# State-space loop of a hybrid decoder step: the real part of the turned products is added by TensorE in PSUM, the imaginary part is subtracted and scanned by VectorE meanwhile

## The chip, the cores and the metric

The kernel runs on one core of one Trainium2 chip. The metric is the device time of one execution in microseconds (us). Engines are named PE (TensorE), DVE (VectorE), ACT (ScalarE), POOL (GpSimd) and SP (SyncE, which issues transfers).

## The reference

One inference step of two layers for 256 prompt tokens and 8 x 4 sample tokens, 2048 channels wide. Layer 0 mixes tokens with a diagonal complex state-space model (S5), layer 1 with a gated linear recurrence; each is followed by a mixer that gathers rows of two tables of experts for every token. The change touches only the S5 mixer, whose core is:

```python
bu_re = jnp.einsum("btgc,gpc->btgp", u, bb_re)
bu_im = jnp.einsum("btgc,gpc->btgp", u, bb_im)
...
_, _, s_re, s_im = lax.associative_scan(_s5_combine, (a_re, a_im, bu_re, bu_im), axis=1)
y = (jnp.einsum("btgp,gcp->btgc", s_re, c_re.astype(jnp.float32))
     - jnp.einsum("btgp,gcp->btgc", s_im, c_im.astype(jnp.float32)))
```

The state s[t] = a s[t-1] + bu[t] is complex, with a = decay x exp(i phi). The kernel takes the turn out of the recurrence: bu is multiplied by exp(-i phi t), scanned with the real decay alone, and turned back by exp(i phi t).

## The kernel before

After the first normalisation the prompt goes through 16 tiles of 128 channels (k = 0 to 15; 8 groups of 16 channels, 64 states each, laid out as 4 quarters q of 128 states x 256 tokens, so a tile of one part is 128 x 1024). Each engine has its own program, written out by hand in order, and counts in semaphores which step of which tile is done. Nothing is reordered: an engine that waits holds back all that stands behind.

In the order of the data, for tile k:

- POOL: `discrete_b` scales the input matrices (L463 to L469, counts `s5_bx`), one tile ahead. `sample_states` runs the four sample tokens through the recurrence, 5 small instructions a token (L484 to L491, counts `s5_bsd`); it waits for `s5_bsc`, ACT's copy of the sample inputs. `diagonal` (L451) and a copy (L500) follow.
- PE: `s5_in_part` turns the two matrices (L763), waits for ACT's copy of them (`s5_btc`), for the spread inputs (`s5_ux`) and until DVE has read the PSUM banks 0 to 3 (`s5_bur`), and fills these banks with the real (0, 1) and imaginary (2, 3) part of bu (L770), bank 4 with that of the sample tokens (L772); it counts `s5_bu`. `s5_out_part(k - 1)` (L783 to L795) multiplies the states of the tile before with the output matrices; it waits for DVE's products (`s5_p`) and for POOL's sample states (`s5_bsd`), and counts `s5_y`. `gate_sums` (L803) adds a part of the gate product of an earlier tile.
- ACT, in tile k: `tables(k + 1)` makes sine and cosine of the next tile (L921 to L925) from the fractions that DVE made (`s5_f`); then the copy of the sample inputs of tile k (L955, counts `s5_bsc`), `spread_u(k + 1)` (L935), `matrices(k + 1)` (L944, counts `s5_btc`), `turns(k + 2)` (L914, L915, counts `s5_prod`), `gelu_y(k - 1)` (L929) and `negative_c` (L940).
- DVE, in tile k: `fractions(k + 1)` (L1289, counts `s5_f`), two tiny instructions for the final states (L1328, L1329), four products of bu with cosine and sine out of PSUM (L1303 to L1306), the sum (L1308) and the difference (L1309) that make the turned real and imaginary part, eight scans of 256 tokens (L1313: four real, four imaginary), and four products that turn back (L1319 to L1322, counts `s5_p`), which wait for `s5_y`.
- SP loads matrices b and c two tiles ahead.

After tile 15 come the rest of the gate product and the expert mixers; all of it waits for the last tile.

Of the kernel before, what the change touches and what calls it, by code (L numbers as in the profile page):

```python
# [199 lines left out]
def hybrid_step(nc, x, norms, slabs, keys, chan, s5_vec, s5_bc, s5_h0, lru_in, u0, v0, u1, v1,  # L200
                y_out, ys_out, s5p_out, s5s_out, lru_out):
    experts_u, experts_v = [u0, u1], [v0, v1]
    with ExitStack() as ctx:
# [3 lines left out]
        def sem(name):  # L207
            return ctx.enter_context(nc.semaphore(name))
# [129 lines left out]
        s5_bsc, s5_bsd, s5_prod, s5_f = sem("s5_bsc"), sem("s5_bsd"), sem("s5_prod"), sem("s5_f")  # L338
        s5_tab, s5_p, s5_y, s5_yg = sem("s5_tab"), sem("s5_p"), sem("s5_y"), sem("s5_yg")
        s5_sf, stores = sem("s5_sf"), sem("stores")  # L340
        y_stored, pool_go = sem("y_stored"), sem("pool_go")
        lru_xc = sem("lru_xc")
        gate_mm, lru_sp, lru_a = sem("gate_mm"), sem("lru_sp"), sem("lru_a")
# [227 lines left out]
        def _(pe):  # L571
# [185 lines left out]
            def s5_in_part(i, h):  # L757
# [15 lines left out]
                                          start=True, stop=True)  # L773
                mm.then_inc(s5_bu, 1)

            def s5_out_part(k, h):

                pe.wait_ge(s5_dd, k + 1)
# [32 lines left out]
            for bank in (6, 7):  # L811
                nc.tensor.matmul(ps[:, bank, :], zeros[:], W[:, 0, 0:BANK], start=True, stop=False, skip_group_check=True)
            s5_in_part(0, 0)
            s5_in_part(0, 1)
            s5_out_part(0, 0)
            for i in range(1, KT // 2):
                for h in range(2):
                    s5_in_part(i, h)
                    s5_out_part(2 * i + (h - 1), 1 - h)
                    gate_sums(2 * i + (h - 2))  # L820
            s5_out_part(KT - 1, 1)
            gate_sums(KT - 2)
# [375 lines left out]
        def _(dve):  # L1198
# [5 lines left out]
            def settle(ins):  # L1204

                ins.then_inc(vstep, 1)
                dve.wait_ge(vstep, st.next())
# [78 lines left out]
            def fractions(k1, plus=PRY):  # L1286

                dve.wait_ge(s5_prod, k1 + 1)
                V.scalar_tensor_tensor(PRD, plus, ROUND, PRD, ALU.subtract, ALU.subtract).then_inc(s5_f, 1)  # L1289

            def s5_tile(i, h, first=False, last=False):
                k = 2 * i + h
                if not last:
                    fractions(k + 1)
                if not first:
                    final_states(k - 1)
                dve.wait_ge(s5_bu, k + 1)
                dve.wait_ge(s5_tab, k + 1)
                re = ps[:, 0:2, :].rearrange("p b (q t) -> p (b q) t", q=2)
                im = ps[:, 2:4, :].rearrange("p b (q t) -> p (b q) t", q=2)  # L1300
                cos, sin = COS[:, h], SIN[:, h]

                V.tensor_tensor(M[0], re, cos, ALU.mult)  # L1303
                V.tensor_tensor(M[1], im, sin, ALU.mult)
                V.tensor_tensor(M[2], im, cos, ALU.mult)
                V.tensor_tensor(M[3], re, sin, ALU.mult).then_inc(s5_bur, 1)  # L1306
                dve.wait_ge(s5_bur, k + 1)
                V.tensor_tensor(M[0], M[0], M[1], ALU.add)  # L1308
                settle(V.tensor_tensor(M[2], M[2], M[3], ALU.subtract))  # L1309

                for src, dst in ((M[0], M[1]), (M[2], M[3])):
                    for q in range(QK):
                        ins = V.tensor_tensor_scan(dst[:, q, :], dec[:, bass.ds(k * QK + q, 1)].to_broadcast([P, SEQ]),  # L1313
                                                   src[:, q, :], 0.0, ALU.mult, ALU.add)
                settle(ins)

                if not first:
                    dve.wait_ge(s5_y, k)
                V.tensor_tensor(PR[0], cos, M[1], ALU.mult)  # L1319
                V.scalar_tensor_tensor(PR[1], sin, -1.0, M[3], ALU.mult, ALU.mult)  # L1320
                V.tensor_tensor(PR[2], sin, M[1], ALU.mult)
                V.tensor_tensor(PR[3], cos, M[3], ALU.mult).then_inc(s5_p, 1)  # L1322

            def final_states(k):
# [391 lines left out]
```

## Time and profile before

| | us |
|---|---|
| median of 3 runs | 3820.39 (3816.16 to 3825.04) |
| the profiled execution's own time | 3814.39 |
| its span, first to last instruction | 3812.5 |
| first products of tile 0 begin | 44.34 |
| first products of tile 15 begin | 335.95 |
| last output part of the loop begins | 355.98 |

The S5 loop is thus the stretch from about 44 to 361 us, 8% of the span. Of the span DVE is busy 63%, PE 75% and POOL 52%, but these shares are over stages of different kinds: most of the span is the expert mixers, which move 420 GB/s. A shorter or longer loop shifts everything behind it.

### The profile page before, as it was taken

The page shows a single profiled execution, that of the slowest core. Times are in us where ns is not written, and L with a number is a line of the kernel's source. Part 1 is how long each engine was busy: PE and PEld are TensorE (multiplying, and loading weights), DVE is VectorE, ACT ScalarE, POOL GpSimd, SP SyncE. Part 2 cuts the span into 40 slices and gives each one's busy share as a digit, 9 for nine tenths or more (in the row PEclk, how much of TensorE's full clock was granted, in tenths as well). Part 3 has the DMA queues.
Part 4 walks back from the last instruction along what each step waited for, and adds up shares of the span by engine and source line. Part 5 has one row for each costly group of instructions (what it writes and reads, how often), then busy time and mean ns, then how long its engine had stood idle before and what let it go on. Part 6 is the DMA issues. An engine that isn't in the chain of part 4 may idle for free.

```text
span 3812.5 us, 29979 instructions
## 1 busy us (share of the span) xinstructions
PE 2853.5 (75%) x10504; PEld 1626.6 (43%) x10504; DVE 2404.7 (63%) x3321; ACT 650.7 (17%) x1569; POOL 1989.6 (52%) x1620
## 2 busy tenths in 40 slices
PE   4555985777666778888987788888877687666667
PEld 2223762333222325666644456664644342222222
DVE  7997057667776556566466676665456666565653
ACT  6663020110000101221010012221010111000000
POOL 5886016655666554434455554345455555555662
PEclk8777997988888999999998999999988899888888
DMA  2002349999999999999999999999999999999998
GB/s 97 14 12 78 134 175 396 419 423 423 421 424 425 427 427 426 422 422 415 425 427 420 427 422 416 423 422 424 427 427 417 420 396 427 427 427 427 427 427 326
DMA packets 197785, 1407.01 MB, mean 369 GB/s; under 512 B 21984, under 2 KB 26336, under 8 KB 26864
## 3 DMA queue, kind: packets, MB, share of 16 engines
q0 software_dynamic: 166064, 1208.62, 75.8%
q1 hardware_dynamic: 31296, 196.39, 12.6%
q8 instruction: 84, 1.38, 0.1%
q14 instruction: 53, 0.43, 0.0%
q10 hardware_dynamic: 288, 0.18, 0.0%
HBM read 1401.86 MB, written 3.24 MB: 369 GB/s over the span
## 4 chain that ended last, share of the span: by engine, by line
DMA 42%; PE 20%; POOL 17%; DVE 13%; issue 6%; ACT 2%; POOLq 0%; DVEq 0%; ACTq 0%
DMA arena<-in_v_dram,arena 27%; DMA arena<-in_u_dram,arena 13%; PE ps L668 12%; PE ps L615 6%; POOL arena L556 6%; POOL arena L545 5%; DMA W<-in_slabs_dram 3%; DVE arena L1438 3%; DVE X L1466 1%; POOL arena L485 1%; POOL arena L487 1%; POOL arena L463 1%; POOL arena L491 1%; PE ps L680 1%; DVE arena L1371 1%
## 5 line engine op out<-in xcount | busy, mean ns | idle before, releaser
L668 PE MATMUL ps<-arena 128*128 128x512 f32 x3584 | 1810.1, 662 | 683.1 <-DMA arena<-in_v_dram,arena 524.9
L1438 DVE CUSTOM_DVE_ANT_0 arena<-arena,HN 128x2048 f32<-128x2048 f32 x576 | 1311.7, 2291 | 1083.6 <-DMA arena<-in_u_dram,arena 1082.8
L556 POOL DMA_INDIRECT arena<-in_v_dram,arena x576 | 870.1, 1511 | 1196.2 <-PE ps L668 847.7
L668 PEld LDWEIGHTS ps<-arena 128*128 128x128 f32 x3584 | 736.7, 213 | 1723.3 <-issue 954.0
L545 POOL DMA_INDIRECT arena<-in_u_dram,arena x576 | 841.0, 1460 | 524.5 <-DVE arena L1431 183.3
L615 PE MATMUL ps<-HT,W 128*128 128x160 f32 (+2 forms) x3584 | 522.0, 307 | 38.5 <-DMA W<-in_slabs_dram 35.9
L615 PEld LDWEIGHTS ps<-HT,W 128*128 128x128 f32 x3584 | 485.8, 192 | 84.3 <-DMA W<-in_slabs_dram 41.2
L1047 ACT ACTIVATE arena<-arena 128x4 f32<-128x4 f32 x144 | 29.6, 205 | 2079.9 <-DVE arena L1438 2079.7
L1466 DVE SCALAR_TENSOR_TENSOR X<-arena,X 128x2048 f32<-128x2048 f32 x128 | 301.0, 2352 | 63.5 <-DMA arena<-in_v_dram,arena 37.8
L615 PE MATMUL ps<-arena,W 128*128 128x160 f32 (+2 forms) x1440 | 234.4, 325 | 15.9 <-DMA W<-in_slabs_dram 15.9
L615 PEld LDWEIGHTS ps<-arena,W 128*128 128x128 f32 x1440 | 209.7, 193 | 43.9 <-DMA W<-in_slabs_dram 17.8
L1056 ACT ACTIVATE arena<-ident,arena 128x128 f32<-128x128 f32 x384 | 124.8, 388 | 21.2 <-PE ps L668 21.2
L783 PE MATMUL ps<-HT,arena 128*128 128x288 f32 x32 | 20.8, 753 | 131.4 <-POOL arena L491 131.4
L1313 DVE TENSOR_TENSOR_SCAN arena<-arena 128x256 f32<-128x256 f32 x128 | 88.7, 761 | 2.1 <-DVE arena L1309 1.9
L1353 DVE TENSOR_TENSOR arena<-arena 128x288 f32 x16 | 7.3, 458 | 110.8 <-ACT arena L998 110.8
L770 PE MATMUL ps<-arena 128*128 128x512 f32 x128 | 63.7, 621 | 8.4 <-ACT arena L944 8.4
L783 PEld LDWEIGHTS ps<-HT,arena 128*128 128x128 f32 x32 | 8.0, 311 | 133.9 <-issue 133.9
L1027 ACT ACTIVATE arena<-ps 128x288 f32<-128x288 f32 (+2 forms) x48 | 15.9, 331 | 241.0 <-PE ps L615 241.0
L789 PE MATMUL ps<-HN,arena 128*32 128x256 f32 x512 | 54.3, 598 | 0.0
L585 PE MATMUL ps<-ident,HN 128*128 128x128 f32 (+1 forms) x192 | 30.6, 313 | 31.2 <-DVE HN L1218 19.4
L680 PE MATMUL ps<-HN,W 128*128 128x160 f32 (+1 forms) x256 | 41.5, 313 | 10.5 <-ACT HN L1114 10.4
L463 POOL TENSOR_TENSOR arena<-arena 128x128 f32<-128x128 f32 x64 | 48.1, 781 | 1.6 <-issue 1.3
(217 smaller groups left out, 1886.5 us busy)
## 6 DMA issues: line engine op xcount, KB each, us to landing
W<-in_slabs_dram SPq DMA_DIRECT2D x168, 1024.0 KB, 10.1
arena<-in_u_dram,arena POOLq DMA_INDIRECT x576, 15.3
arena<-in_v_dram,arena POOLq DMA_INDIRECT x576, 14.3
GB<-in_norms_dram SPq DMA_DIRECT2D x7, 1024.0 KB, 14.2
arena<-in_s_bc_dram SPq DMA_DIRECT2D x32, 128.0 KB, 2.1
X<-in_x_dram SPq DMA_DIRECT2D x3, 1024.0 KB, 7.1
GB<-in_keys_dram SPq DMA_DIRECT2D x2, 1024.0 KB, 10.9
out_y_dram<-HN SPq DMA_DIRECT2D x2, 1024.0 KB, 10.5
```

Source lines behind the costliest of these rows:

```text
L463: ins = nc.gpsimd.tensor_tensor(t[n], b[c], f[e], ALU.mult)
L545: pool.indirect_dma_start(ring[:, r, :], None, experts_u[n // LAYER_ROUNDS], bass.IndirectOffsetOnAxis(ap=GI[:, at:at + 1], axis=0)).then_ ...
L556: pool.indirect_dma_start(ring[:, HALF + r, :], None, experts_v[n // LAYER_ROUNDS], bass.IndirectOffsetOnAxis(ap=GI[:, at:at + 1], axis=0) ...
L615: mm = nc.tensor.matmul(ps[:, bank, 0:width], W[:, slot, P * k:P * (k + 1)], rhs(k), start=(k == 0), stop=(k == KT - 1))
L668: mm = nc.tensor.matmul(ps[:, ACC_BANK + c, :], diag[:, slot, :], ring[:, HALF + r, BANK * c:BANK * (c + 1)], start=first and r == 0, stop ...
L680: mm = nc.tensor.matmul(ps[:, bank, 0:CHUNK[c]], W[:, slot, at:at + P], XC[c][:, 2 * (b // 4) + e, :], start=(e == 0), stop=(e == 1))
L770: nc.tensor.matmul(ps[:, 2 * c + e, :], BT[:, c, :], UX[:, 2 * e:2 * e + 2, NS:NT], start=True, stop=True)
L789: nc.tensor.matmul(ps[rows, 5, NS:NT], c, PR[n][:, q, :], start=False, stop=(n == 3), skip_group_check=True)
L1056: A(diag[:, m % DIAGS, :], (ident if tile_of(n) < 2 else repsum)[:], ACT.Copy, scale=WG[:, at:at + 1]).then_inc(diag_set, 1)
L1313: ins = V.tensor_tensor_scan(dst[:, q, :], dec[:, bass.ds(k * QK + q, 1)].to_broadcast([P, SEQ]), src[:, q, :], 0.0, ALU.mult, ALU.add)
L1438: V.tensor_tensor_reduce(ring[:, r, :], ring[:, r, :], HN[:, tile_of(n), :], 1.0, 0.0, ALU.mult, ALU.add, A8[:, n % TURN, r:r + 1]).then_i ...
L1466: V.scalar_tensor_tensor(X[:, t, :], ring[:, HALF + r, :], WG[:, at:at + 1], X[:, t, :], ALU.mult, ALU.add).then_inc(add_done, 1)
```

## The change

DVE no longer adds the two products of the real part. PE does: an identity matrix is multiplied with the products M[0] and M[1], and both land in the same PSUM bank, one on the other, in the banks 0 and 1 from which bu's real part has been read by then (`s5_sums`, four matmuls of 128 x 512, between `s5_out_part` and `gate_sums`). Its wait `s5_turned` is counted by DVE's third product, its end `s5_sum` is waited for by DVE. Meanwhile DVE makes the last product, the difference and the four imaginary scans. `fractions(k + 1)` and `final_states(k - 1)` move from ahead of the products to behind the imaginary scans. The four real scans then read PSUM, and `s5_bur`, which lets PE refill the banks, is counted after them and no longer after the products. ACT, POOL and SP keep their programs word for word.

```diff
+            def s5_sums(k):
+
+                pe.wait_ge(s5_turned, k + 1)
+                for e in range(2):
+                    nc.tensor.matmul(ps[:, e, :], ident[:], M[0][:, 2 * e:2 * e + 2, :], start=True, stop=False)
+                    mm = nc.tensor.matmul(ps[:, e, :], ident[:], M[1][:, 2 * e:2 * e + 2, :], start=False, stop=True)
+                mm.then_inc(s5_sum, 1)
+
...
             s5_in_part(0, 0)
+            s5_sums(0)
             s5_in_part(0, 1)
             s5_out_part(0, 0)
+            s5_sums(1)
             for i in range(1, KT // 2):
                 for h in range(2):
                     s5_in_part(i, h)
                     s5_out_part(2 * i + (h - 1), 1 - h)
+                    s5_sums(2 * i + h)
                     gate_sums(2 * i + (h - 2))
...
             def s5_tile(i, h, first=False, last=False):
                 k = 2 * i + h
-                if not last:
-                    fractions(k + 1)
-                if not first:
-                    final_states(k - 1)
                 dve.wait_ge(s5_bu, k + 1)
                 dve.wait_ge(s5_tab, k + 1)
...
-                V.tensor_tensor(M[0], re, cos, ALU.mult)
                 V.tensor_tensor(M[1], im, sin, ALU.mult)
-                V.tensor_tensor(M[2], im, cos, ALU.mult)
-                V.tensor_tensor(M[3], re, sin, ALU.mult).then_inc(s5_bur, 1)
-                dve.wait_ge(s5_bur, k + 1)
-                V.tensor_tensor(M[0], M[0], M[1], ALU.add)
+                if not first:
+                    dve.wait_ge(s5_p, k)
+                V.tensor_tensor(M[3], re, sin, ALU.mult)
+                V.tensor_tensor(M[0], re, cos, ALU.mult).then_inc(s5_turned, 1)
+                settle(V.tensor_tensor(M[2], im, cos, ALU.mult))
                 settle(V.tensor_tensor(M[2], M[2], M[3], ALU.subtract))
 
-                for src, dst in ((M[0], M[1]), (M[2], M[3])):
+                def scans(src, dst):
                     for q in range(QK):
                         ins = V.tensor_tensor_scan(dst[:, q, :], dec[:, bass.ds(k * QK + q, 1)].to_broadcast([P, SEQ]),
                                                    src[:, q, :], 0.0, ALU.mult, ALU.add)
-                settle(ins)
+                    return ins
+
+                scans(M[2], M[3])
+                if not last:
+                    fractions(k + 1)
+                if not first:
+                    final_states(k - 1)
+                dve.wait_ge(s5_sum, k + 1)
+                scans(re, M[0]).then_inc(s5_bur, 1)
+                dve.wait_ge(s5_bur, k + 1)
```

On DVE, from the fractions of tile 2's tables to the last product of tile 1, before (the rows name line, operation, output<-input and size; `ps` is PSUM, `HN` holds the products that turn back, all else is in `arena`; scans stand as SCALAR_TENSOR_TENSOR of 128x256):

```order
L1289 SCALAR_TENSOR_TENSOR arena<-HN,arena 128x1024 [waits s5_prod]
L1328 TENSOR_TENSOR arena<-HN 128x4 [waits s5_p]
L1329 TENSOR_TENSOR arena<-HN 128x4
L1303 TENSOR_TENSOR arena<-ps,arena 128x1024 [waits s5_tab,s5_bu]
L1304 TENSOR_TENSOR arena<-ps,arena 128x1024
L1305 TENSOR_TENSOR arena<-ps,arena 128x1024
L1306 TENSOR_TENSOR arena<-ps,arena 128x1024
L1308 TENSOR_TENSOR arena<-arena 128x1024 [waits s5_bur]
L1309 TENSOR_TENSOR arena<-arena 128x1024
L1313 SCALAR_TENSOR_TENSOR arena<-arena 128x256 [waits vstep]
L1313 SCALAR_TENSOR_TENSOR arena<-arena 128x256 x7
L1319 TENSOR_TENSOR HN<-arena 128x1024 [waits s5_y,vstep]
```

The same tile on DVE after the change, from its first product to the first that turns back (L1311 to L1316 are the four products, L1317 the difference, L1321 the scans, L1301 the fractions):

```order
L1311 TENSOR_TENSOR arena<-ps,arena 128x1024 [waits s5_tab,s5_bu]
L1314 TENSOR_TENSOR arena<-ps,arena 128x1024 [waits s5_p]
L1315 TENSOR_TENSOR arena<-ps,arena 128x1024
L1316 TENSOR_TENSOR arena<-ps,arena 128x1024
L1317 TENSOR_TENSOR arena<-arena 128x1024 [waits vstep]
L1321 SCALAR_TENSOR_TENSOR arena<-arena 128x256 [waits vstep]
L1321 SCALAR_TENSOR_TENSOR arena<-arena 128x256 x3
L1301 SCALAR_TENSOR_TENSOR arena<-HN,arena 128x1024 [waits s5_prod]
L1345 TENSOR_TENSOR arena<-HN 128x4 [waits s5_p]
L1321 SCALAR_TENSOR_TENSOR arena<-arena,ps 128x256 [waits s5_sum]
L1321 SCALAR_TENSOR_TENSOR arena<-arena,ps 128x256 x3
L1336 TENSOR_TENSOR HN<-arena 128x1024 [waits s5_y,s5_bur]
```

The sum L1308 is gone, the fractions have moved from ahead of the products to behind the first four scans, and a wait for PE (`s5_sum`) stands ahead of the last four.

On PE, one round of the loop after the change, from the matrices of tile k to its sums (L764 to L773 is `s5_in_part`, L792 to L804 `s5_out_part` of the tile before, L781 and L782 the new `s5_sums`):

```order
L764 MATMUL ps<-ident,arena 128x128 [waits s5_bsc,s5_btc,s5_bx]
L764 MATMUL ps<-ident,arena 128x128
L771 MATMUL ps<-arena 128x512 [waits s5_bur,s5_ux,s5_btc]
L771 MATMUL ps<-arena 128x512
L773 MATMUL ps<-arena 128x128
L771 MATMUL ps<-arena 128x512 x2
L773 MATMUL ps<-arena 128x128
L792 MATMUL ps<-HT,arena 128x288 [waits s5_bsd,s5_p,s5_yg,s5_cn,s5_dd]
L798 MATMUL ps<-HN,arena 32x256 x16
L804 MATMUL ps<-arena 32x32 x8
L781 MATMUL ps<-arena,ident 128x512 [waits s5_turned]
L782 MATMUL ps<-arena,ident 128x512
```

The sums of tile k stand behind the output part of tile k - 1 with all its waits; before, the gate sums followed there at once.

On ACT, whose program is the same before and after, tile 1 begins with these rows (L933 to L937 are the tables, L967 the copy of the sample inputs, L947 the spread inputs, L956 the matrices):

```order
L933 ACTIVATE arena<-arena 128x1024 [waits s5_f,s5_p]
L935 ACTIVATE arena<-arena 128x1024 [waits astep]
L937 ACTIVATE arena<-arena,cst 128x1024 [waits astep]
L967 ACTIVATE arena<-ps 128x256 [waits s5_bu]
L947 ACTIVATE arena<-HT 32x288 x4
L956 ACTIVATE arena<-ps 128x256 [waits s5_bt]
```

Nothing moves in it; its first row waits for the fractions (`s5_f`), which DVE now makes later in the tile.

## Rows read from the trace of the kernel before

**Rows 1.** A stretch of the loop: busy us of PE, PEld, DVE, ACT, POOL; granted clock.

```profile
178.00:336.00 158.00, 88.96 (x576) 47.78 (x576) 156.27 (x171) 98.47 (x169) 136.62 (x225) 0.78 0.08 26
```

**Rows 2.** Timeline of DVE, one tile: start us, length us, line, count, [idle before <-releaser].

```profile
198.04 1.21 DVE L1303 TENSOR_TENSOR arena<-ps,arena 128x1024 f32<-128x1024 f32 x1
...
202.68 1.42 DVE L1308 TENSOR_TENSOR arena<-arena 128x1024 f32<-128x1024 f32 x1
204.02 1.41 DVE L1309 TENSOR_TENSOR arena<-arena 128x1024 f32<-128x1024 f32 x1
205.59 5.78 DVE L1313 TENSOR_TENSOR_SCAN arena<-arena 128x256 f32<-128x256 f32 x8 [0.16 <-DVE arena L1309]
211.40 1.33 DVE L1319 TENSOR_TENSOR HN<-arena 128x1024 f32<-128x1024 f32 x1
...
216.47 1.28 DVE L1289 SCALAR_TENSOR_TENSOR arena<-HN,arena 128x1024 f32<-128x1024 f32 x1
...
217.89 1.21 DVE L1303 TENSOR_TENSOR arena<-ps,arena 128x1024 f32<-128x1024 f32 x1
```

**Rows 3.** Timeline of DVE, tile 0 and the start of tile 15.

```profile
43.20 1.23 DVE L1289 SCALAR_TENSOR_TENSOR arena<-HN,arena 128x1024 f32<-128x1024 f32 x1 [10.47 <-ACT HN L915]
44.34 1.22 DVE L1303 TENSOR_TENSOR arena<-ps,arena 128x1024 f32<-128x1024 f32 x1
45.47 1.22 DVE L1304 TENSOR_TENSOR arena<-ps,arena 128x1024 f32<-128x1024 f32 x1
...
51.51 5.25 DVE L1313 TENSOR_TENSOR_SCAN arena<-arena 128x256 f32<-128x256 f32 x8
56.79 1.22 DVE L1319 TENSOR_TENSOR HN<-arena 128x1024 f32<-128x1024 f32 x1
...
335.95 1.21 DVE L1303 TENSOR_TENSOR arena<-ps,arena 128x1024 f32<-128x1024 f32 x1
```

**Rows 4.** Timeline of ACT beside the tiles of Rows 2.

```profile
209.34 0.38 ACT L944 ACTIVATE arena<-ps 128x256 f32<-128x256 f32 x1 [5.97 <-PE ps L763]
...
217.94 1.06 ACT L921 ACTIVATE arena<-arena 128x1024 f32<-128x1024 f32 x1
...
221.17 0.36 ACT L955 ACTIVATE arena<-ps 128x256 f32<-128x256 f32 x1
221.44 1.78 ACT L935 ACTIVATE arena<-HT 32x288 f32 x4
```

**Rows 5.** Timeline of POOL beside the tiles of Rows 2.

```profile
198.21 0.32 POOL L484 TENSOR_TENSOR arena<-arena 128x64 f32<-128x64 f32 x1 [0.18 <-POOL arena L491]
...
200.10 0.32 POOL L484 TENSOR_TENSOR arena<-arena 128x64 f32<-128x64 f32 x1 [0.18 <-POOL arena L491]
...
209.20 0.29 POOL L484 TENSOR_TENSOR arena<-arena 128x64 f32 x1 [0.40 <-POOL arena L469]
...
212.88 1.30 POOL L485 TENSOR_TENSOR arena<-arena 128x64 f32<-128x64 f32 x1
...
221.39 0.27 POOL L491 TENSOR_TENSOR arena<-arena 128x32 f32<-128x32 f32 x1
```

**Rows 6.** Timeline of PE: beside Rows 2, then the first and the last output part.

```profile
202.06 1.30 PE L783 MATMUL ps<-HT,arena 128*128 128x288 f32 x2 [8.01 <-POOL arena L491]
...
207.08 1.85 PE L803 MATMUL ps<-arena,W 128*128 128x288 f32 x8
...
211.81 1.88 PE L770 MATMUL ps<-arena 128*128 128x512 f32 x4
213.53 0.38 PE L772 MATMUL ps<-arena 128*128 128x128 f32 x2
...
64.08 1.30 PE L783 MATMUL ps<-HT,arena 128*128 128x288 f32 x2 [8.05 <-POOL arena L491]
...
68.25 0.44 PE L763 MATMUL ps<-ident,arena 128*128 128x128 f32 x2
...
355.98 1.30 PE L783 MATMUL ps<-HT,arena 128*128 128x288 f32 x2 [9.74 <-POOL arena L491]
```

More of the change, by code:

```diff
@@ L340, in hybrid_step @@
         s5_sf, stores = sem("s5_sf"), sem("stores")
+        s5_turned, s5_sum = sem("s5_turned"), sem("s5_sum")
         y_stored, pool_go = sem("y_stored"), sem("pool_go")
@@ L1314, in s5_tile @@
                                                    src[:, q, :], 0.0, ALU.mult, ALU.add)
-                settle(ins)
+                    return ins
[7 more added lines that the diff above has]
+                dve.wait_ge(s5_bur, k + 1)
                 if not first:
                     dve.wait_ge(s5_y, k)
-                V.tensor_tensor(PR[0], cos, M[1], ALU.mult)
+                V.tensor_tensor(PR[0], cos, M[0], ALU.mult)
                 V.scalar_tensor_tensor(PR[1], sin, -1.0, M[3], ALU.mult, ALU.mult)
-                V.tensor_tensor(PR[2], sin, M[1], ALU.mult)
+                V.tensor_tensor(PR[2], sin, M[0], ALU.mult)
                 V.tensor_tensor(PR[3], cos, M[3], ALU.mult).then_inc(s5_p, 1)
```

## The prediction

> **What bounds the kernel now.** Read first the timeline of DVE in the S5 loop. In a tile from the middle its instructions follow each other without a gap: products from 198.04, sum at 202.68, difference at 204.02, scans at 205.59, turning back at 211.40, fractions at 216.47, next tile at 217.89, so 19.85 us a tile [rows 2]; over a stretch of 158 us DVE is busy 156.3 [rows 1]. From tile 0 at 44.34 to tile 15 at 335.95 [rows 3] a tile takes 291.61 / 15 = 19.44 us on the mean. So each microsecond taken from DVE is worth 15 to 16 us, as long as nothing else then ends last.
>
> Next the other engines, for how close behind they are. PE idles 8 us of each tile and is released by POOL's last sample step [rows 6]: its output part starts 4.02 us into DVE's tile (202.06 against 198.04) and ends at 207.08, 4.3 us before DVE needs it at 211.40. POOL is close to full too (136.6 of 158 us busy, the rest pauses of 0.2 to 0.4 us on its own semaphores) [rows 1, 5]. It works at two speeds: while DVE reads PSUM, a sample step of five instructions takes 200.10 - 198.21 = 1.89 us, 0.38 each; while DVE turns back with both inputs in SBUF, one POOL instruction takes 1.3 us (212.88), about one for each DVE instruction [rows 2, 5]. ACT has gaps (5.97 us ahead of its matrices) [rows 4].
>
> **The change, part by part.** On DVE the sum goes: 204.02 - 202.68 = 1.34 us a tile [rows 2]. The products, the difference, the scans and the fractions stay in number, so DVE's own work is 19.85 - 1.34 = 18.51 us. Were DVE still the bound, this would save some 20 us.
>
> The four real scans now read PSUM. The trace before has no such scan. Products out of PSUM start 45.47 - 44.34 = 1.13 us apart, and the fractions, of the same size with both inputs in SBUF, take 44.34 - 43.20 = 1.14 [rows 3]; from that I take the scan at its undisturbed price, (56.79 - 51.51) / 8 = 0.66 us [rows 3], and as the upper end 0.73, the price in the middle of the loop (5.81 / 8) [rows 2]. The Trainium skill (VectorE: DVE Perf Modes, "The TRN2 errata") has a longer fixed part for PSUM inputs, 120 cycles against 58 at 0.96 GHz: an estimate of 0.065 us more a scan, 0.26 us a tile; the products' rows do not show it, and the sum by it would be 2 us longer.
>
> On PE come four matmuls of 128 x 512. In the input part two such matmuls (four records) take 213.53 - 211.81 = 1.72 us [rows 6], so four take 3.44. At the mean granted clock of the stretch, 0.78 [rows 1], it would be 4.4, the upper end. They stand behind the output part of the tile before, so they inherit its wait for POOL.
>
> The dear part is the move of the fractions. In tile k they release ACT's tables of tile k + 1, and ACT works in order: behind the tables stand the copy of the sample inputs of tile k, on which POOL's sample states wait, the spread inputs and the matrices, on which PE's input part waits. Before, the fractions were made as a tile began. Now they end after four products with their settling (202.68 - 198.04 = 4.64), the difference (205.59 - 204.02 = 1.57), four scans (2.64 to 2.90) and themselves (1.14 to 1.28): 9.99 to 10.39 us into the tile [rows 2, 3]; with some contention taken out since the sum is gone I take 10.0, and 9.75 as the low end, an estimate. From there two loops close.
>
> Loop A, of one tile: fractions end (216.47 + 1.28 = 217.75) to the end of the spread inputs (221.44 + 1.78 = 223.22), 5.47 us [rows 2, 4]; matrices and input part, from 209.34 to 213.53 + 0.38 = 213.91, 4.57 us [rows 4, 6]; 0.1 to DVE. Then tile k + 1 can begin: 10.0 + 10.14 = 20.15 us a tile, 19.9 to 20.5.
>
> Loop B, of two tiles: fractions end at 10.0; tables and the copy of the sample inputs end 3.78 later (221.53 against 217.75) [rows 2, 4]; then POOL's sample states. Here POOL is no longer busy when the copy comes, at 13.8, so the wait is real. Its 20 instructions: those beside the real scans and the next tile's products run at 0.38, the four beside the turning back at DVE's pace, 5.07 us together (216.47 - 211.40) [rows 2, 5]; 16 x 0.38 + 5.0 = 11.1 us. The low end, with 4 x 1.14 beside DVE, is 10.6; the high end is what it took before, 221.66 - 209.20 = 12.5 [rows 5]. Then 0.25 to PE and the output part, 207.08 - 202.06 = 5.02 (4.17 in tile 0) [rows 6]; the sums, 3.44 (to 4.4); the real scans of tile k + 1, 2.7 with their wait (to 2.9); the turning back, 5.0 (4.6 to 5.1) [rows 2, 3]. Then tile k + 2 begins. 10.0 + 3.8 + 11.1 + 0.25 + 5.0 + 3.45 + 2.7 + 5.0 = 41.3 us for two tiles, 20.65 a tile; by the low ends 39.3, by the high ones 44.4, thus 19.65 to 22.2.
>
> Loop B is the longer; I take 20.6. DVE will stand idle some 2 us a tile ahead of its real scans. Against 19.44 that is 15 x 1.16 = 17.4 us; tiles 0 and 1 have less ahead of their sums and run at loop A's pace, 2 x 0.45 = 0.9 less; tile 0 no longer has the fractions ahead of it and begins up to 1.1 us earlier, as soon as its input part is there, I take 0.5. Behind tile 15's start nothing is won or lost: the last output part began 355.98 - 335.95 = 20.0 us after it [rows 3, 6] and will begin after some 20.5. Sum: +16 us. The input part's later start (`s5_bur` after the real scans) is hidden: it needs about 4.2 us and the turning back covers 5.0; uncovered it would cost the difference each tile. Everything behind the loop shifts as it is. Against the profiled execution's own 3814.39 us this is 3830; the median of the runs shown lies 6.0 us above that execution, so I forecast 3836.
>
> The Trainium skill (SBUF — State Buffer, "Who interferes with whom") says that a DVE instruction with one SBUF input leaves GpSimd alone and one with two blocks its reads. By that the real scans out of PSUM let POOL run at 0.38; were they to hold it as the SBUF ones do, about two POOL instructions fewer would pass, 0.7 us in loop B, and the sum would be 5 us longer.
>
> **The rivals.** (1) Loop B is shorter than I think, because POOL meets less contention or the output part runs at 4.2 us as in tile 0; loop A alone then binds, at 19.95 to 20.3 us a tile: 15 x 0.7 less 1 gives +9 us, 3829. For it: both lower prices have rows. Against: the output part took 5.0 in nearly every later tile. (2) Loop B is longer: the sums at the lower clock (4.4) and the scans as slow as before bring it above 21.2 a tile, +27 us or more, 3847. For it: PE idles ahead of each output part, and the stretch's clock is 0.78. (3) No change that can be told: the fractions come at 9.5 or sooner, since POOL stands idle in that part of the tile, and loop A gives 19.0 to 19.9; about +3 us, 3823. (4) Faster: the fractions' place does not matter and DVE's 18.5 us bind; 15 x (18.1 - 19.44) = -20 us, 3800, where 18.1 is the mean tile less the sum. It decides if the path from the fractions back to DVE's next tile, 10.15 us, fitted into 18.5 - 10.0 = 8.5 us. For it: all these durations are from one engine's row each and some could overlap. Against: ACT's copy, spread and matrices stand in one queue behind the tables, and no row shows them shorter.
>
> **How the numbers follow.** What can be told from no change here is about 0.2%, 7.6 us. Forecast (loop B, +12 to +27 us) 0.58; rival 1, of which nearly all is above +7.6 us, 0.16; rival 2 0.08; rival 3 0.11; rival 4 0.07. Slower 0.58 + 0.16 + 0.08 = 0.82, same 0.11, faster 0.07. The range runs from +7 us (rival 1's lower edge) to +28 us, 3827 to 3848: it leaves out rivals 3 and 4 and part of 2.
>
> **What would show it.** In the changed profile: L1308's add gone; DVE idle ahead of the real scans, about 2 us a tile, released by PE's sums; ACT idle ahead of its first table until the fractions, with the copy of the sample inputs at about 14 us into the tile where it was at 3.3; POOL idle some 3 us a tile ahead of its first sample step; tiles of 20.2 to 21 us, perhaps alternating; the sums 3.4 to 3.5 us. If DVE has no idle time and tiles take 18.5 us, the step on ACT's queue is wrong. If tiles take about 20.1 and DVE waits for `s5_bu` at the start of a tile and not for the sums, rival 1 is right. If the real scans take over 0.73 us each, their price is.

## The result and the profile after

| | before | after |
|---|---|---|
| median, us | 3819.37 (6 runs, 3816.16 to 3825.04) | 3858.66 (6 runs, 3851.17 to 3861.77) |
| span of the profiled execution | 3812.5 | 3859.6 |
| first products of tile 0 | 44.34 | 44.48 |
| first products of tile 15 | 335.95 | 377.19 |
| last output part of the loop begins | 355.98 | 393.20 |
| mean tile of the loop | 19.44 | 22.18 |

The ratio is 1.010, interval 1.0087 to 1.0113: slower, as forecast, but by 39.3 us and not by 16, which is outside the range.

The time is lost in the loop. From tile 0 to tile 15 it takes (377.19 - 44.48) - (335.95 - 44.34) = 41.1 us more, 2.74 a tile; behind tile 15's start 4.0 us come back, since the last output part begins 16.0 us after it and no longer 20.0, so that the end of the loop lies 37.2 us later. The two profiled executions differ by 47.1 us, thus some 10 us more than that: 38.3 were lost by the first gather of the expert mixers (541.08 before, 579.34 after), and the rest, 8.8, behind it, in code that the change does not touch. Of these 8.8 us, 7.8 are spread between executions: the profiled one of before (3814.39) lies 5.0 us below its median, the profiled one of after (3861.44) 2.8 above. By the medians, 39.3 us apart, some 1 us is left behind the gather. In the other kernels of this study, whose mixers are the same too, that rest took 3273 to 3285 us in the one execution profiled (3271.4 before, 3280.3 here), and not in the order of their loops; for them it stays unexplained.

The stretch that answers to [rows 1], by busy us of PE, PEld, DVE, ACT, POOL and the granted clock, the table of windows:

```profile
178.00:336.00 158.00, 107.95 (x610) 56.81 (x610) 120.39 (x143) 86.86 (x147) 86.64 (x205) 0.85 0.04 12
```

DVE, busy 156.3 of 158 us before, is busy 120.4 now, and POOL 86.6 where it was 136.6. Nobody is full. What each waits for, from 130 to 450 us (us in total, times, longest):

```profile
ACT arena L933 <- DVE arena L1301: 95.8, 10, 9.9
POOL arena L485 <- ACT arena L967: 87.1, 11, 9.0
DVE arena L1311 <- PE ps L773: 61.7, 12, 6.4
...
PE ps L764 <- ACT arena L967: 44.3, 11, 4.8
...
PE ps L771 <- ACT arena L956: 16.0, 11, 1.6
```

Read from the third row on, it is a ring: DVE's first product (L1311) waits for PE's input part (L773); PE's input part for ACT's matrices (L956), and its transposes for ACT's copy (L967); ACT's tables (L933) for DVE's fractions (L1301), which DVE makes behind its first product. That is loop A of the prediction. Of DVE waiting for the sums (L782), which would have been loop B, there is no row.

One tile of DVE, as in [rows 2], and the start of the two that follow:

```profile
199.10 1.22 DVE L1311 TENSOR_TENSOR arena<-ps,arena 128x1024 f32<-128x1024 f32 x1 [5.57 <-PE ps L773]
...
205.14 2.44 DVE L1321 TENSOR_TENSOR_SCAN arena<-arena 128x256 f32<-128x256 f32 x4 [0.16 <-DVE arena L1317]
207.50 1.20 DVE L1301 SCALAR_TENSOR_TENSOR arena<-HN,arena 128x1024 f32<-128x1024 f32 x1
...
208.76 2.41 DVE L1321 TENSOR_TENSOR_SCAN arena<-arena,ps 128x256 f32<-128x256 f32 x4
211.21 1.23 DVE L1336 TENSOR_TENSOR HN<-arena 128x1024 f32<-128x1024 f32 x1
...
214.73 1.31 DVE L1339 TENSOR_TENSOR HN<-arena 128x1024 f32<-128x1024 f32 x1
220.60 1.23 DVE L1311 TENSOR_TENSOR arena<-ps,arena 128x1024 f32<-128x1024 f32 x1 [4.56 <-PE ps L773]
...
243.47 1.23 DVE L1311 TENSOR_TENSOR arena<-ps,arena 128x1024 f32<-128x1024 f32 x1 [5.57 <-PE ps L773]
```

From 199.10 to 216.04 (214.73 + 1.31) everything follows with no wait for another engine, the real scans (208.76) too; then DVE idles 4.56 us, and 5.57 in the next tile. Tiles of 21.50 and 22.87 us alternate.

ACT beside it, as in [rows 4]:

```profile
208.73 1.06 ACT L933 ACTIVATE arena<-arena 128x1024 f32<-128x1024 f32 x1 [9.89 <-DVE arena L1301]
...
211.96 0.36 ACT L967 ACTIVATE arena<-ps 128x256 f32<-128x256 f32 x1
212.22 1.78 ACT L947 ACTIVATE arena<-HT 32x288 f32 x4
```

And PE, as in [rows 6], from the sums of this tile to those of the next, and the last one:

```profile
202.98 1.13 PE L781 MATMUL ps<-arena,ident 128*128 128x512 f32 x2
...
206.51 1.68 PE L812 MATMUL ps<-arena,W 128*128 128x288 f32 x8
212.47 0.66 PE L764 MATMUL ps<-ident,arena 128*128 128x128 f32 x2 [4.27 <-ACT arena L967]
214.47 3.78 PE L771 MATMUL ps<-arena 128*128 128x512 f32 x4 [1.34 <-ACT arena L956]
...
218.46 1.88 PE L771 MATMUL ps<-arena 128*128 128x512 f32 x4
220.18 0.38 PE L773 MATMUL ps<-arena 128*128 128x128 f32 x2
222.84 0.72 PE L792 MATMUL ps<-HT,arena 128*128 128x288 f32 x2 [2.28 <-POOL arena L492]
...
225.48 1.13 PE L781 MATMUL ps<-arena,ident 128*128 128x512 f32 x2
...
393.20 1.30 PE L792 MATMUL ps<-HT,arena 128*128 128x288 f32 x2 [7.24 <-DVE HN L1339]
```

The first half of the input part takes 3.78 us and the second 1.88; before, the second took 1.88 too [rows 6], and the first 1.98. The table of windows shows why; the granted clock is the column that reads 1.00 or 0.50. First the kernel before, its output part (202.06) and its input part (209.77):

```profile
202.06:207.08 5.02, 5.02 (x51) 2.33 (x51) 4.83 (x6) 1.28 (x3) 4.49 (x6) 0.50 0.02 3
209.77:213.91 4.14, 4.14 (x12) 2.04 (x12) 4.11 (x5) 4.12 (x9) 3.69 (x6) 1.00 0.02 6
```

Then the changed kernel, its output part (200.3) and the two halves of its input part (214.5, 218.5):

```profile
200.30:203.00 2.70, 2.66 (x51) 1.58 (x51) 2.70 (x4) 0.00 (x0) 2.33 (x7) 1.00 0.02 6
...
214.50:218.00 3.50, 3.50 (x4) 1.48 (x5) 1.54 (x2) 3.50 (x8) 2.97 (x7) 0.50 0.00 0
218.50:220.50 2.00, 2.00 (x7) 0.92 (x6) 0.00 (x0) 1.97 (x4) 1.55 (x7) 1.00 0.00 0
```

TensorE's clock has two levels here, 0.50 (1.2 GHz) and 1.00 (2.4 GHz). Before, the input part ran at 1.00, in 4.14 us, and the output part, behind an idle time of 8 us, at 0.50, in 5.02 us. The change has turned that round: PE pauses ahead of the input part, on ACT, and the output part comes close behind it. The output part now takes 2.64 us (222.84 to 225.48) and the input part 6.09 (214.47 to 220.56). But the input part is the one in loop A.

### The profile page after: what moved, and what is told of

Same layout as the page of the kernel before. It is cut to its first block, busy times and chain, and to the rows that moved or that the text cites. A ratio compares the mean times of both kernels' runs of the same rounds, so it can differ in the third digit from the quotient of the medians.

```text
span 3859.6 us, 30218 instructions
## 1 busy us (share of the span) xinstructions
PE 2923.9 (76%) x10632; PEld 1665.2 (43%) x10632; DVE 2365.9 (61%) x3305; ACT 650.4 (17%) x1569; POOL 1902.3 (49%) x1620
## 4 chain that ended last, share of the span: by engine, by line
DMA 42%; PE 26%; DVE 14%; POOL 10%; issue 5%; ACT 3%; DVEq 0%; ACTq 0%; POOLq 0%
DMA arena<-in_v_dram,arena 27%; PE ps L669 14%; DMA arena<-in_u_dram,arena 11%; PE ps L616 7%; POOL arena L557 5%; POOL arena L546 5%; DMA W<-in_slabs_dram 4%; DVE arena L1455 2%; PE ps L771 2%; DVE X L1483 1%; PE ps L681 1%; DVE arena L1321 1%; DVE HN L1519 1%; DVE arena L1388 1%; DVE arena L1381 1%
## 5 line engine op out<-in xcount | busy, mean ns | idle before, releaser
L669 PE MATMUL ps<-arena 128*128 128x512 f32 x3584 | 1807.4, 661 | 685.7 <-DMA arena<-in_v_dram,arena 531.0
L669 PEld LDWEIGHTS ps<-arena 128*128 128x128 f32 x3584 | 736.2, 212 | 1723.7 <-issue 955.7
L616 PEld LDWEIGHTS ps<-arena,W 128*128 128x128 f32 x1440 | 212.9, 196 | 44.2 <-DMA W<-in_slabs_dram 18.1
L771 PE MATMUL ps<-arena 128*128 128x512 f32 x128 | 96.4, 896 | 22.3 <-ACT arena L956 22.3
L485 POOL TENSOR_TENSOR arena<-arena 128x64 f32<-128x64 f32 (+1 forms) x64 | 31.6, 494 | 138.1 <-ACT arena L967 129.3
L1311 DVE TENSOR_TENSOR arena<-ps,arena 128x1024 f32<-128x1024 f32 x16 | 19.6, 1225 | 88.7 <-PE ps L773 88.7
L771 PEld LDWEIGHTS ps<-arena 128*128 128x128 f32 x128 | 34.0, 293 | 55.4 <-issue 27.8
L764 PE MATMUL ps<-ident,arena 128*128 128x128 f32 x32 | 8.8, 369 | 61.8 <-ACT arena L967 61.8
L1455 DVE DVE_READ_ACCUMULATOR2_ANT arena<- 128x1 f32 x576 | 47.4, 82 | 0.0
```

The lines of the kernel that those rows point to most:

```text
L616: mm = nc.tensor.matmul(ps[:, bank, 0:width], W[:, slot, P * k:P * (k + 1)], rhs(k), start=(k == 0), stop=(k == KT - 1))
L669: mm = nc.tensor.matmul(ps[:, ACC_BANK + c, :], diag[:, slot, :], ring[:, HALF + r, BANK * c:BANK * (c + 1)], start=first and r == 0, stop ...
L771: nc.tensor.matmul(ps[:, 2 * c + e, :], BT[:, c, :], UX[:, 2 * e:2 * e + 2, NS:NT], start=True, stop=True)
L1455: V.tensor_tensor_reduce(ring[:, r, :], ring[:, r, :], HN[:, tile_of(n), :], 1.0, 0.0, ALU.mult, ALU.add, A8[:, n % TURN, r:r + 1]).then_i ...
```

## The experiments

Nine kernels ran, in three groups on two chips, each compared with the kernel before on the same chip. Theories: **A**, loop A binds and its input part is slow because PE pauses ahead of it; **B**, the forecast's loop over two tiles by way of POOL binds. "Tile" below is the mean of 15 tiles in the profiled execution.

**The change without the move of the fractions.** Here DVE makes `fractions` and `final_states` ahead of the products, as before; all else is the change.

```diff
             def s5_tile(i, h, first=False, last=False):
                 k = 2 * i + h
+                if not last:
+                    fractions(k + 1)
+                if not first:
+                    final_states(k - 1)
...
                 scans(M[2], M[3])
-                if not last:
-                    fractions(k + 1)
-                if not first:
-                    final_states(k - 1)
```

> The whole change is kept, but the fractions and the final states stand ahead of the products again, as before the change. Theory (the moved fractions hold ACT's queue, and with it PE's input part): ACT's copy of the sample inputs is back at 3 to 4 us into the tile, DVE has no idle time left, a tile takes 18.0 to 18.6 us, and the time is 12 to 21 us below the kernel before (about 3800 to 3808). Rival (the sums on PE, or the banks given back only after the real scans, are what delays the input part): DVE still waits for the input part at the start of each tile, tiles stay above 21 us, and the time stays 30 to 40 us above the kernel before.

Measured: 3787.49 against 3821.23, ratio 0.9918 (0.9903 to 0.9933); tile 17.85. It beats both kernels, and by more than the 12 to 21 us expected: 33.7 us below the kernel before. In the profiled executions the end of the loop comes 28.6 us sooner (the last output part begins at 327.40). DVE's timeline:

```profile
204.53 1.21 DVE L1315 TENSOR_TENSOR arena<-ps,arena 128x1024 f32<-128x1024 f32 x1
...
209.17 1.23 DVE L1321 TENSOR_TENSOR arena<-arena 128x1024 f32<-128x1024 f32 x1
210.55 2.57 DVE L1325 TENSOR_TENSOR_SCAN arena<-arena 128x256 f32<-128x256 f32 x4 [0.16 <-DVE arena L1321]
213.04 2.39 DVE L1325 TENSOR_TENSOR_SCAN arena<-arena,ps 128x256 f32<-128x256 f32 x4
215.47 1.23 DVE L1336 TENSOR_TENSOR HN<-arena 128x1024 f32<-128x1024 f32 x1
...
220.29 1.34 DVE L1301 SCALAR_TENSOR_TENSOR arena<-HN,arena 128x1024 f32<-128x1024 f32 x1
...
221.86 1.21 DVE L1315 TENSOR_TENSOR arena<-ps,arena 128x1024 f32<-128x1024 f32 x1
```

No idle time here (DVE waits for the sums now and then, 6.0 us in all from 60 to 330 us), and 17.33 us for this tile, 2.52 less than the 19.85 of [rows 2]. The sum that went is only 1.34 of it. The eight scans take 215.47 - 210.55 = 4.92 where they took 5.81, the difference 1.38 where it took 1.57, the turning back 4.82 where it took 5.07. This is one tile; on the mean, waits included, a tile is 19.44 - 17.85 = 1.59 shorter. POOL in the same stretch:

```profile
214.81 0.32 POOL L486 TENSOR_TENSOR arena<-arena 128x64 f32<-128x64 f32 x1
...
216.77 1.25 POOL L492 TENSOR_TENSOR arena<-arena 128x32 f32<-128x32 f32 x1
```

During the real scans out of PSUM (213.04 to 215.43) POOL takes 0.27 to 0.35 us for an instruction; while DVE turns back with both inputs in SBUF, 1.08 to 1.30. The Trainium skill (SBUF — State Buffer, "Who interferes with whom") has it so, one SBUF input leaving GpSimd alone and two holding up its reads, and the trace agrees, with the scans out of PSUM on the free side (0.32 against 1.25 in the rows).

PE's input part stands behind a pause here too, of 2.08 us, and its first half takes 3.58 us (from 215.58, granted clock 0.52). It ends at 221.33 all the same, 0.5 us before DVE comes for it. So the slow input part costs nothing here, where DVE's own work binds and not loop A.

**The move of the fractions alone.** The kernel before, with its sum on DVE; only the fractions, the final states and the order of the scans are as in the change.

```diff
-                if not last:
-                    fractions(k + 1)
-                if not first:
-                    final_states(k - 1)
...
+                if not first:
+                    dve.wait_ge(s5_p, k)
...
-                for src, dst in ((M[0], M[1]), (M[2], M[3])):
+                for src, dst in ((M[2], M[3]), (M[0], M[1])):
...
+                    if dst is M[3]:
+                        if not last:
+                            fractions(k + 1)
+                        if not first:
+                            final_states(k - 1)
```

> The kernel before with its add on DVE; alone the fractions and final states are moved behind the first four scans (the imaginary ones, which now come first). Theory: the fractions end about 11.4 us into the tile (4.64 + 1.34 + 1.57 + 2.7 + 1.2), the path from there to the next input part's end takes 10.2 us at the full clock and 12 to 13 at the lower, so a tile takes 21.6 to 24.4 us and the time is 33 to 75 us above the kernel before, though PE has no sums to make. Rival (sums and late return of the banks): within 5 us of the kernel before.

Measured: 3875.56, 54.3 us above the kernel before, ratio 1.0143 (1.0125 to 1.0161); tile 23.29, both as expected. Its waits, from 130 to 350 us:

```profile
ACT arena L921 <- DVE arena L1289: 97.5, 9, 11.1
...
PE ps L763 <- ACT arena L955: 75.9, 9, 8.9
...
DVE arena L1299 <- PE ps L772: 50.6, 10, 5.6
```

It is the same ring with no sums on PE at all. So the move is the cost, and the sums are not. Within the change the move costs 22.18 - 17.85 = 4.33 us a tile: without it the kernel is 33.7 us faster than before, with it 39.3 slower.

**Is it loop B?** ACT copies the sample inputs ahead of its tables, so that POOL begins its sample states long before the fractions and loop B no longer runs over them.

```diff
-                if not last:
-                    if not first:
-                        act.wait_ge(s5_p, k)
-                    tables(k + 1, 1 - h)
...
+                if not last:
+                    if not first:
+                        act.wait_ge(s5_p, k)
+                    tables(k + 1, 1 - h)
                 if not last:
```

(The first four lines stood ahead of the copy, and stand behind it now.)

> The changed kernel with one step of ACT moved: the copy of the sample inputs comes ahead of the tables, so POOL's sample states and the output part no longer wait for the fractions; the spread inputs and the matrices still do. Loop A (fractions, tables, matrices, input part) as the bound: tiles stay at 21 to 23 us, within 6 us of the changed kernel. Loop B (POOL's sample states, output part, sums) as the bound, as forecast: tiles fall to 20 us and below, 20 to 30 us below the changed kernel.

Measured: 3853.48, ratio 1.0087 (1.007 to 1.0104); tile 21.88. For B the time had to fall 20 to 30 us below the change; it fell by 5, and the tile stays in the range expected for A. B falls. PE of this kernel:

```profile
210.85 3.78 PE L771 MATMUL ps<-arena 128*128 128x512 f32 x4 [6.37 <-ACT arena L956]
...
217.49 0.39 PE L773 MATMUL ps<-arena 128*128 128x128 f32 x2
```

The transposes are early now (204.09) and the pause lies behind them, in one piece of 6.37 us; the input part takes 7.03 (210.85 to 217.88).

**Does the pause make the input part slow?** Three kernels fill it with matmuls that add zeros to the bank of the gate sums. First four of them, then two, behind each gate sum:

```diff
+                    for _ in range(4):
+                        nc.tensor.matmul(ps[:, 6, :], zeros[:], W[:, 0, 0:BANK], start=False, stop=False,
+                                         skip_group_check=True)
```

> The changed kernel with four more matmuls of zeros (128 x 512, 3.44 us) behind each gate sum, where PE otherwise idles; they add zeros to a bank of gate sums. Theory with the clock as the missed price: the input part, 6.1 to 7.1 us in the changed kernel, is back to 4.1 to 4.6 us at the higher clock, tiles take 19.7 to 20.6 us, and the time is 4 to 16 us above the kernel before, 23 to 35 below the changed one. If the input part is long for another cause, it stays at 6 to 7 us and the time stays within 5 us of the changed kernel.

> The changed kernel with two matmuls of zeros (1.72 us) behind each gate sum, where the run with four had them. Four held the next matrices back themselves; two leave PE free before ACT's copy of the sample inputs comes. Theory with the clock as the missed price: the input part stays at 4.1 to 4.6 us, tiles take 20.0 to 21.0 us, and the time is 10 to 22 us above the kernel before, where the forecast lay. If the clock falls all the same in the pause that is left, or if it is not the clock, the time stays 34 to 42 us above.

Measured: with four 3850.83, ratio 1.0077 (1.0061 to 1.0093), tile 21.55; with two 3850.79, ratio 1.0083 (1.0065 to 1.0101), tile 21.66. With four, the gain expected of theory A was missed; with two, the outcome is near the worse of the two cases expected. PE with four, then with two:

```profile
210.69 1.98 PE L771 MATMUL ps<-arena 128*128 128x512 f32 x4 [0.47 <-ACT arena L959]
...
218.75 1.12 PE L792 MATMUL ps<-HT,arena 128*128 128x288 f32 x2 [3.92 <-POOL arena L492]
```

```profile
233.67 0.41 PE L764 MATMUL ps<-ident,arena 128*128 128x128 f32 x2 [1.70 <-ACT arena L970]
235.66 3.78 PE L771 MATMUL ps<-arena 128*128 128x512 f32 x4 [1.59 <-ACT arena L959]
...
301.45 1.98 PE L771 MATMUL ps<-arena 128*128 128x512 f32 x4 [1.56 <-ACT arena L959]
...
310.21 1.30 PE L792 MATMUL ps<-HT,arena 128*128 128x288 f32 x2 [4.62 <-POOL arena L492]
```

The windows of the two input parts with two, granted clock in the third column from the end:

```profile
235.66:242.87 7.21, 7.21 (x12) 3.33 (x12) 1.57 (x2) 6.83 (x12) 5.78 (x17) 0.57 0.00 0
301.45:305.59 4.14, 4.14 (x12) 2.04 (x12) 2.41 (x2) 4.12 (x9) 3.46 (x7) 1.00 0.00 0
```

With four, the input part takes 4.14 us again (210.69 to 214.83), as expected, but the filler delays the transposes, and now the output part stands behind a pause, of 3.92 us; from 130 to 350 us DVE waits for the sums in ten tiles, 13.2 us in all: one loop is mended and another takes its place. With two, pauses of 1.70 and 1.59 us are left and the input part is slow as before (235.66 to 242.87 = 7.2).

Late in the same execution this turns. At 299.51 the transposes follow the filler at once, one pause of 1.56 us is left, the input part takes 4.14 us at 1.00, and it is the output part that stands behind a pause (4.62 us, granted clock 0.60). The tiles that begin at 285.58, 305.63 and 326.32 take 20.05, 20.69 and 20.60 us, where those of 219.81 and 242.91 took 23.10 and 21.24. So the same program, in one execution, has the slow input part with the long tile and the fast one with the short tile.

This shows the cause of the input part's duration; its price in the loop is still mixed with what the filler delays. For that the filler has to stand where it delays nothing: behind the transposes, in the kernel with the early copy, where the pause is in one piece.

```diff
+                for _ in range(5 if i else 0):
+                    nc.tensor.matmul(ps[:, 6, :], zeros[:], W[:, 0, 0:BANK], start=False, stop=False,
+                                     skip_group_check=True)
```

> The run in which ACT's copy of the sample inputs comes first, with five matmuls of zeros (4.3 us) between PE's transposes and the input part, where PE idled 6.4 us. Loop B cannot bind there, so this prices loop A at the higher clock alone. Theory (the clock is what loop A was mis-priced by): the input part takes 4.1 to 4.3 us in place of 6 to 7, tiles take 19.2 to 19.8 us, and the time is from 6 us below to 8 us above the kernel before, 28 to 40 us below the same kernel without the zeros. If not the clock: tiles of 21 us and more, 30 us and more above.

Measured: 3834.89, ratio 1.004 (1.0025 to 1.0056); tiles of 19.72 from the third to the last but one. PE, and the window of the input part:

```profile
214.69 4.46 PE L767 MATMUL ps<-W,zeros 128*128 128x512 f32 x10
...
220.99 1.99 PE L774 MATMUL ps<-arena 128*128 128x512 f32 x4 [1.84 <-ACT arena L959]
```

```profile
220.99:225.14 4.15, 4.15 (x12) 2.04 (x12) 2.32 (x2) 4.13 (x9) 3.81 (x5) 1.00 0.00 0
```

Matmuls that compute nothing make the kernel 18.6 us faster than the same kernel without them, and tile 15 begins 25.6 us sooner (346.26 against 371.86). The input part takes 4.15 us, and the tile is 19.72: loop A at the higher level of the clock. The input part is as expected, but the time missed its range by some 10 us: it is 16.4 us above the kernel before, where at most 8 was expected, and 18.6 below the kernel without the zeros, where at least 28 was. The loop's end lies 6.3 us behind that of before (362.28 against 355.98); most of the rest is behind the first gather, whose stretch is the longest of all here (3284.7 us), and stays unexplained.

**Shorter paths from the fractions to the input part.** First ACT's order: copy, spread inputs and matrices ahead of the tables, the fractions as late as in the change.

```diff
-                if not last:
-                    if not first:
-                        act.wait_ge(s5_p, k)
-                    tables(k + 1, 1 - h)
...
+                    if not first:
+                        act.wait_ge(s5_p, k)
+                    tables(k + 1, 1 - h)
```

(The call now stands behind the matrices.)

> The changed kernel, with ACT's order alone changed: the copy of the sample inputs, the spread inputs and the matrices come ahead of the tables, so that nothing but the tables waits for the late fractions. Theory (ACT's queue): the wait for the input part goes, tiles take 18.2 to 19.5 us and the time is from 20 us below to equal with the kernel before. Rival (sums, late banks): as the changed kernel, 30 to 40 us above the kernel before.

Then DVE's order: the fractions ahead of the imaginary scans instead of behind them.

```diff
+                if not last:
+                    fractions(k + 1)
+                if not first:
+                    final_states(k - 1)
                 scans(M[2], M[3])
-                if not last:
-                    fractions(k + 1)
-                if not first:
-                    final_states(k - 1)
```

> The changed kernel with the fractions and final states between the difference and the imaginary scans: they end about 7.2 us into the tile in place of 9.7. Theory (the path from the fractions to the next input part's end, 10.2 us at the higher clock, 11.9 to 13.3 at the lower): tiles take 17.4 (DVE's own work) to 19.5 us, and the time is 0 to 30 us below the kernel before; the tile follows the fractions' end one for one. If the fractions count only as work ahead of the products, or the scans out of PSUM are what costs, tiles stay at 21 us or more.

Measured: 3824.76, ratio 1.0008 (0.9999 to 1.0018), tile 19.86; and 3818.92, ratio 0.9999 (0.999 to 1.0009), tile 19.42. Either move alone gives back nearly all that the change cost and none of what it could win. The first missed its expectation by little (19.5 us a tile at most, no slower than before), the second lies at the edge of it. The waits from 130 to 350 us, of the first and of the second:

```profile
PE ps L792 <- ACT arena L941: 63.4, 11, 5.8
...
DVE arena L1320 <- PE ps L782: 29.2, 11, 3.4
```

```profile
PE ps L792 <- POOL arena L492: 40.1, 10, 6.4
...
DVE arena L1325 <- PE ps L782: 18.2, 8, 5.2
```

In both the wait for the input part has given way, in the second all but 5.0 us of it, to DVE's wait for the sums: behind loop A lie loops through the output part. In the second it waits for POOL, as in loop B. In the first it waits for ACT's `gelu_y` of the tile before (L941), which frees the output part's PSUM bank and now stands behind tables that come later; that is a ring which neither A nor B names.

**The best version with the early copy.** Fractions first, and the copy of the sample inputs ahead of the tables (the edits of the first and the third experiment together).

> The changed kernel with the fractions ahead of the products, as in the best run so far, and ACT's copy of the sample inputs ahead of the tables too, so that POOL can begin its sample states earlier. In that best run DVE still waited 6.0 us for the sums in all. Theory: these waits go, tiles come to 17.2 to 17.7 us from a mean of 17.85, and the time is 33 to 41 us below the kernel before. If POOL is then slowed by meeting more of DVE's two-input work, there is no gain: 28 to 34 us below.

Measured: 3791.91, ratio 0.9931 (0.9918 to 0.9945), tile 18.05: 26.6 us below the kernel before, short of both cases expected, and not better than fractions first alone (intervals overlap). The waits for the sums do go: from 60 to 300 us they are 1.1 us in all, where fractions first alone has 4.3 (in 13 tiles each). But by the means of the same stretch, DVE's four instructions that turn back, its fractions and the first of its tiny instructions take 0.6 us a tile more than with fractions first alone (the fractions 1.42 us against 1.33), which is more than the 0.25 us of waits that went. That an earlier POOL, which meets more of DVE's work with two SBUF inputs, is what lengthens them fits these figures; no run shows it apart.

## Why the prediction failed, though its direction came right

The step that failed is "Loop B is the longer; I take 20.6", and with it the term of loop A "matrices and input part ... 4.57 us". Loop A binds, and this term of it was mis-sized: 6.56 and 7.56 us came for 4.57. The mechanism of rival 1 (loop A alone binds) came, with none of its size.

What held is that the dear part is the move of the fractions, by way of ACT's queue: the first two experiments show it. That the kernel is clearly slower is in part luck. With the input part at the higher level of the clock, loop A is 19.55 and loop B 18.6 to 19.8 us a tile (below), at most 0.4 above the 19.44 of before, some 5 us in all, less than the 7.6 us that the forecast took for no change. The size of the loss came from a clock that stood in no case of the forecast for the input part.

*Loop A* was forecast at 10.0 + 5.47 + 4.57 + 0.1 = 20.15. By the rows of after, for the tile from 199.10: the fractions end at 208.70, 9.60 into the tile; the spread inputs end at 214.00, 5.30 later; the input part begins 0.47 after that and takes 6.09; 0.04 to DVE: 21.50. In the next tile 9.94, 5.32, 0.46, 7.10 and 0.05 give 22.87. The fractions and ACT came out 0.2 to 0.6 us better than forecast together; the matrices and the input part 2.0 and 3.0 worse. The 4.57 was read from rows in which PE came from other work, at the granted clock 1.00; the wait that I forecast myself, on ACT's queue, puts a pause ahead of exactly these matmuls. I looked at the mean clock of the stretch (0.78) for the sums and did not ask which matmuls would stand behind a pause afterwards. At the duration of the higher level, which the filler runs gave back, loop A is 21.50 - 6.09 + 4.14 = 19.55, and the run with the filler in the right place had 19.72, 0.3 a tile more than before: about rival 3.

*Loop B* was forecast at 41.3 us for two tiles. The rows of after give: fractions 9.60, to the end of the copy (212.32) 3.62, POOL's sample states 10.27 (to 222.59, forecast 11.1), 0.25, output part 2.64 (forecast 5.02), sums 3.54 (to 229.02), then the real scans 2.44 and the turning back 4.83: 37.2, or 18.6 a tile. The output part, which now comes close behind the input part, is at 1.00. By 5.02 it would be 39.6, 19.8 a tile. In fact DVE does not reach the real scans of the next tile before 230.62, 1.6 us behind the sums.

*The wait at the real scans*, some 2 us a tile in the forecast, is thus not there, and DVE's idle time lies at the start of the tile instead. The signs that I had named for rival 1 (waiting for the input part, not for the sums) are those that came; ACT waits for the fractions as forecast, and the copy comes 12.9 us into the tile (forecast 14). POOL's pause ahead of its sample states was put at 3 us and is up to 9.0.

*Right by size*: the sums take 3.5 us (202.98 to 206.51; forecast 3.44, from rows at 1.00), and the later `s5_bur` is hidden: the real scans end at 211.17, 3.3 us before the input part gets its matrices. The real scans out of PSUM were put at 0.66 us each and take (211.21 - 208.76) / 4 = 0.61; those out of SBUF take (207.50 - 205.14) / 4 = 0.59, with POOL idle beside both. The 0.66 was no undisturbed price: in tile 0 of the kernel before POOL worked beside these scans, at 0.42 to 0.70 us an instruction from 51.78 to 56.9. The estimate of 0.065 us more for PSUM, from the figures of the Trainium skill (VectorE: DVE Perf Modes, "The TRN2 errata"), is not seen; the rows have 0.02.

*Behind tile 15* the forecast had 20.5 us to the last output part; it begins 16.0 after, 4.5 better, since without a wait for POOL it is released by DVE's turning back (7.24 idle <- L1339 in PE's last row).

*Rival 4* said that the fractions' place does not matter and DVE's own work binds. The place matters; with the fractions ahead of the products again DVE's work does bind, at 17.85 a tile, below even the 18.1 that I had given it.

Open: why the input part's second half ran at 0.65 mean clock in every other tile and at 1.00 in the tiles between; and the 2 to 13 us by which the untouched mixers of the other kernels' profiled executions are longer than those of before.

## What to carry to other kernels

When a step moves later on one engine, follow what it releases through the in-order queues of the others until the ring closes, and close every ring; the one of one tile may bind though the one of two tiles looks longer. Price matmuls in the new order by what PE will do just before them, not by their row in the old order: here a wait that the change put ahead of one burst made that burst slower (4.14 to 6.09 us and more) and another one faster (5.02 to 2.64). A producer of a long chain (here the fractions) stands first in its engine's tile, and work that only needs an end by the tile's end stands behind it.

## What the runs showed of the hardware that was not expected

- The same twelve matmul records of the input part took 4.14 us at granted clock 1.00 and 6.09 to 7.2 at 0.50 for all or part of it. They were slow, in the first half at least, behind pauses of 4.27 and 1.34 us with only the transposes between, of 6.37 us, of 1.70 and 1.59 us, and in fractions first of 2.08 us; they were not behind one pause of 0.47, 1.56 or 1.84 us with filler, or filler and the transposes, just ahead of it.
- With POOL idle, a scan of 256 tokens costs 0.02 us more out of PSUM than out of SBUF (0.61 against 0.59). In the next tile, with POOL beside the scans out of SBUF, these cost more ((229.35 - 226.77) / 4 = 0.65). Scans out of PSUM let POOL run at 0.27 to 0.35 us an instruction. With less of that contention, the tile shown of the best version is 2.5 us shorter where only a sum of 1.34 us was taken away; the mean tile, waits included, is 1.59 shorter.
